# The final norm and store placed ahead of the branch on a further expert pass

### Which function is being tuned?

```python
def rmsnorm(x, g):
    xf = x.astype(jnp.float32)
    y = xf * lax.rsqrt(jnp.mean(xf * xf, axis=-1, keepdims=True) + EPS)
    return (y * g.astype(jnp.float32)).astype(x.dtype)

def reference(x, ...):
    for i in range(DEPTH):
        x = x + hybrid_mixer(rmsnorm(x, g_mix), ...)
        h = rmsnorm(x, ffn_norms[i])
        x = x + (swiglu(h, *ffn_params[i]) if i % 2 == 0 else moe_swiglu(h, *ffn_params[i]))
    return rmsnorm(x, final_norm)
```

### What does the change do?

The first pass is followed at once by a final norm and a store. Only then comes one branch; a second pass in it ends with a norm and a store of its own, and the branch on a third pass is nested in it. The largest count is read into the register ahead of the last expert on TensorE, VectorE and ScalarE. The norm is computed for each token half by itself: ScalarE squares and sums both halves, each half has its own root and Newton step, and ScalarE scales columns 0 to 511, VectorE columns 512 to 1023 of each half. The output lies in a slot of the weight ring, and the store has four transfers instead of two.

```diff
@@ -267,8 +267,10 @@
         gated_ready, spread_done, spread_ready = sem("gated_ready"), sem("spread_done"), sem("spread_ready")
         y_copied = sem("y_copied")
         out_by_act, out_by_dve, out_stored = sem("out_by_act"), sem("out_by_dve"), sem("out_stored")
+        squares_done = sem("squares_done")
+        final = raw[:, 0, :].rearrange("p (t d) -> p t d", t=TT)
         act_chain = sem("act_chain")
-        dve_chain, dve_chain_end = sem("dve_chain"), sem("dve_chain_end")
+        dve_chain = sem("dve_chain")
         dve_chain_pass = [sem(f"dve_chain_pass{i}") for i in range(1, PASSES)]
 
         def linker(eng, s):
@@ -424,17 +426,30 @@
                     for j, (kind, g, half) in enumerate(ffn_order()):
                         load(FFN0[1] + j, swiglu_src(kind, g, half, *ws), moe_trip(pass_no, e))
 
+            def store(pass_no):
+
+                for t in range(TT):
+                    for half in range(2):
+                        cols = slice(half * WIDE, (half + 1) * WIDE)
+                        sp.wait_ge(out_by_dve if half else out_by_act, TT * pass_no + t + 1)
+                        sp.dma_start(out[0, t * P:(t + 1) * P, cols], final[:, t, cols]).then_inc(out_stored, 16)
+
             experts(0)
             sp.wait_ge(counts_ready, 1)
             most = sp.value_load(counts[0:1, NE:NE + 1], min_val=0, max_val=S)
-            for pass_no in range(1, PASSES):
-                with sp.If(most > CAP * pass_no):
-                    experts(pass_no)
+            store(0)
+            with sp.If(most > CAP):
+                sp.wait_ge(out_stored, 32 * TT)
+                experts(1)
+                store(1)
+                sp.wait_ge(out_stored, 64 * TT)
+                with sp.If(most > 2 * CAP):
+                    experts(2)
+                    store(2)
+                    sp.wait_ge(out_stored, 96 * TT)
                     sp.nop()
-            for t in range(TT):
-                sp.wait_ge(out_by_dve if t else out_by_act, 1)
-                sp.dma_start(out[0, t * P:(t + 1) * P, :], h[:, t, :]).then_inc(out_stored, 16)
-            sp.wait_ge(out_stored, 16 * TT)
+                sp.nop()
+            sp.wait_ge(out_stored, 32 * TT)
 
 
         @block.gpsimd
@@ -472,7 +487,8 @@
             def root(norm_no, r):
 
                 act.wait_ge(var_ready, norm_no + 1)
-                link(act.activation(r, ss[:, 0:r.shape[1]], ACT.Ln))
+                of = ss[:, 0:r.shape[1]] if norm_no < 6 else ss[:, norm_no % TT:norm_no % TT + 1]
+                link(act.activation(r, of, ACT.Ln))
                 act.activation(r, r, ACT.Exp, scale=-0.5).then_inc(root_ready, 1)
 
             def mixer(layer):
@@ -618,6 +634,11 @@
                 if not last:
                     cut_hi(act, 2 * (FFN0[1] + PER_FFN) + CUT_SLOTS - 1, trip)
 
+            def most_tokens():
+
+                act.wait_ge(counts_ready, 1)
+                return act.value_load(counts[0:1, NE:NE + 1], min_val=0, max_val=S)
+
             def experts(pass_no):
                 if pass_no:
                     for m in range(CUT_SLOTS):
@@ -625,18 +646,33 @@
                 gathered_hi(moe_trip(pass_no, 0))
                 with act.Fori(0, NE - 1) as e:
                     expert(pass_no, e, False)
+                most = most_tokens() if not pass_no else None
                 expert(pass_no, NE - 1, True)
-
-            experts(0)
-            act.wait_ge(counts_ready, 1)
-            most = act.value_load(counts[0:1, NE:NE + 1], min_val=0, max_val=S)
-            for pass_no in range(1, PASSES):
-                with act.If(most > CAP * pass_no):
-                    experts(pass_no)
+                return most
+
+            def final_norm(pass_no):
+
+                for t in range(TT):
+                    act.wait_ge(scatter_added, 4 * (NE + 1) * (pass_no + 1) - (TT - 1 - t) * 2)
+                    act.activation(raw[:, 1, t * D:(t + 1) * D], x[:, t, :], ACT.Square, scale=D ** -0.5, accum_out=ss[:, t:t + 1]
+                                   ).then_inc(squares_done, 1)
+                for t in range(TT):
+                    root(6 + TT * pass_no + t, rstd_x[:, t:t + 1])
+                    act.wait_ge(rstd_ready, 7 + TT * pass_no + t)
+                    cols = slice(0, WIDE)
+                    act.activation(final[:, t, cols], final[:, t, cols], ACT.Copy, scale=rstd_x[:, t:t + 1]
+                                   ).then_inc(out_by_act, 1)
+
+            most = experts(0)
+            final_norm(0)
+            with act.If(most > CAP):
+                experts(1)
+                final_norm(1)
+                with act.If(most > 2 * CAP):
+                    experts(2)
+                    final_norm(2)
                     act.nop()
-            root(6, rstd_x)
-            act.wait_ge(rstd_ready, 7)
-            act.activation(h[:, 0, :], h[:, 0, :], ACT.Copy, scale=rstd_x[:, 0:1]).then_inc(out_by_act, 1)
+                act.nop()
 
 
         @block.vector
@@ -681,17 +717,24 @@
                     cut_lo(dve, m)
                 inverse_root(norm_no, rstd_x, link)
 
-            def final_norm(link):
-
-                for t in range(TT):
-                    sum_squares(t, link)
-                variance(6, TT)
+            def final_norm(pass_no, link):
+
                 g = await_gain(6)
                 for t in range(TT):
-                    link(dve.tensor_tensor(h[:, t, :], x[:, t, :], g, ALU.mult))
-                inverse_root(6, rstd_x, link)
-
-                dve.tensor_scalar(h[:, 1, :], h[:, 1, :], rstd_x[:, 1:2], None, ALU.mult).then_inc(out_by_dve, 1)
+                    link(dve.tensor_tensor(final[:, t, :], x[:, t, :], g, ALU.mult))
+                    dve.wait_ge(squares_done, TT * pass_no + t + 1)
+                    dve.tensor_scalar(ss[:, t:t + 1], ss[:, t:t + 1], EPS, None, ALU.add).then_inc(var_ready, 1)
+                for t in range(TT):
+                    dve.wait_ge(root_ready, 7 + TT * pass_no + t)
+                    r, n = rstd_x[:, t:t + 1], newton[:, t:t + 1]
+                    link(dve.tensor_tensor(n, r, r, ALU.mult))
+                    link(dve.tensor_tensor(n, n, ss[:, t:t + 1], ALU.mult))
+                    link(dve.tensor_scalar(n, n, -0.5, 1.5, ALU.mult, ALU.add))
+                    dve.tensor_tensor(r, r, n, ALU.mult).then_inc(rstd_ready, 1)
+                    dve.wait_ge(rstd_ready, 7 + TT * pass_no + t)
+                    cols = slice(WIDE, 2 * WIDE)
+                    dve.tensor_scalar(final[:, t, cols], final[:, t, cols], r, None, ALU.mult
+                                      ).then_inc(out_by_dve, 1)
 
             def copy_transposed(stage, banks=range(4)):
 
@@ -1030,18 +1073,26 @@
                     gates_and_counts()
                 with dve.Fori(0, NE - 1) as e:
                     expert(e, False)
+                most = None if pass_no else dve.value_load(counts[0:1, NE:NE + 1], min_val=0, max_val=S)
                 expert(NE - 1, True)
                 add_scattered((NE + 1) * pass_no + NE)
-
-            experts(0, link)
+                return most
+
+            most = experts(0, link)
             dve.wait_ge(scatter_added, 4 * (NE + 1))
-            most = dve.value_load(counts[0:1, NE:NE + 1], min_val=0, max_val=S)
-            for pass_no in range(1, PASSES):
-                with dve.If(most > CAP * pass_no):
-                    experts(pass_no, linker(dve, dve_chain_pass[pass_no - 1]))
-                    dve.wait_ge(scatter_added, 4 * (pass_no + 1) * (NE + 1))
+            final_norm(0, link)
+            with dve.If(most > CAP):
+                link_1 = linker(dve, dve_chain_pass[0])
+                experts(1, link_1)
+                dve.wait_ge(scatter_added, 8 * (NE + 1))
+                final_norm(1, link_1)
+                with dve.If(most > 2 * CAP):
+                    link_2 = linker(dve, dve_chain_pass[1])
+                    experts(2, link_2)
+                    dve.wait_ge(scatter_added, 12 * (NE + 1))
+                    final_norm(2, link_2)
                     dve.nop()
-            final_norm(linker(dve, dve_chain_end))
+                dve.nop()
 
 
         @block.tensor
@@ -1338,6 +1389,11 @@
                     behind[down_tile(NG - 2) + 1] = next_gather
                 swiglu(FFN0[1], trip, 1, hg_hi, hg_lo, bank[6:8], behind)
 
+            def most_tokens():
+
+                pe.wait_ge(counts_ready, 1)
+                return pe.value_load(counts[0:1, NE:NE + 1], min_val=0, max_val=S)
+
             def experts(pass_no):
                 pe.wait_ge(pick_ready, 2 * TT * pass_no + TT)
                 gather(0)
@@ -1345,17 +1401,19 @@
                 pe.wait_ge(pick_ready, 2 * TT * pass_no + 2 * TT)
                 with pe.Fori(0, NE - 1) as e:
                     expert(pass_no, e, False)
+                most = most_tokens() if not pass_no else None
                 expert(pass_no, NE - 1, True)
 
                 scatter((NE + 1) * pass_no + NE)
-
```

(14 more changed lines are left out.)

### Where does the old version spend its time?

How to read it: one execution, slowest core, us unless ns; L and a number is a source line. 1 busy time by engine, 2 the same in 40 slices (tenths; PEclk the granted TensorE clock), 3 DMA queues, 4 the chain that set the end, 5 groups by cost and what they waited for, 6 DMA issues and landing times.

```text
span 1657.2 us, 21156 instructions
## 1 busy us (share of the span) xinstructions
PE 1567.2 (95%) x7128; PEld 1198.3 (72%) x7128; DVE 1253.3 (76%) x1544; ACT 1057.1 (64%) x1258; POOL 18.8 (1%) x47
## 2 busy tenths in 40 slices
PE   5997999999899779999999999999999999999994
PEld 4776788887777657777777777777777777777772
DVE  5665654544566579889988988988998998998993
ACT  4553444444356347777777777777777777776772
POOL 0010000000001000000000000000000000000000
PEclk9997999999899779999999999999999999999998
DMA  9432555555333139999999999998998998998980
GB/s 324 142 123 64 190 179 179 190 189 178 105 129 109 64 115 332 372 335 330 366 334 332 364 350 322 363 368 301 363 367 300 372 361 301 370 363 305 367 316 28
DMA packets 197585, 437.75 MB, mean 264 GB/s; under 512 B 10132, under 2 KB 26516, under 8 KB 197396
## 3 DMA queue, kind: packets, MB, share of 16 engines
q1 hardware_dynamic: 196516, 433.31, 74.2%
q0 software_dynamic: 1008, 3.67, 0.6%
HBM read 435.91 MB, written 1.05 MB: 264 GB/s over the span
## 4 chain that ended last, share of the span: by engine, by line
PE 84%; DVE 7%; issue 4%; ACT 3%; DMA 1%; DVEq 0%; ACTq 0%; SPq 0%
PE bank L1070 26%; PE bank L1072 25%; PE bank L1071 25%; DVE w_lo L330 2%; PE bank L1306 2%; PE bank L1233 1%; ACT w_hi L325 1%; DVE x_res L1001 1%; DVE hid L776 1%; PE bank L1316 1%; PE bank L1167 1%; PE bank L1154 1%; PE bank L1153 1%; DMA const<-in_const 1%; PE bank L1056 1%
## 5 line engine op out<-in xcount | busy, mean ns | idle before, releaser
L330 DVE TENSOR_TENSOR w_lo<-raw,w_hi 128x1024 fp32r<-128x1024 f32 x820 | 989.6, 1223 | 242.2 <-ACT w_hi L325 228.2
L325 ACT CAST w_hi<-raw 128x1024 fp32r<-128x1024 f32 x820 | 854.5, 1051 | 399.2 <-PE bank L1072 395.7
L1070 PE MATMUL bank<-w_hi,hT_hi 128*112 128x512 f32 (+1 forms) x1376 | 560.7, 408 | 10.8 <-DVE hidT_lo L906 3.6
L1072 PE MATMUL bank<-w_hi,hT_lo 128*112 128x512 f32 (+1 forms) x1376 | 544.6, 396 | 0.0
L1071 PE MATMUL bank<-w_lo,hT_hi 128*112 128x512 f32 (+1 forms) x1376 | 544.1, 395 | 0.0
L1070 PEld LDWEIGHTS bank<-w_hi,hT_hi 128*112 128x112 f32 (+1 forms) x1376 | 248.4, 181 | 99.1 <-issue 17.5
L1072 PEld LDWEIGHTS bank<-w_hi,hT_lo 128*112 128x112 f32 (+1 forms) x1376 | 247.9, 180 | 72.7
L1071 PEld LDWEIGHTS bank<-w_lo,hT_hi 128*112 128x112 f32 (+1 forms) x1376 | 248.8, 181 | 66.9 <-issue 2.0
L1070 PE MATMUL bank<-w_hi,hidT_hi 128*112 128x512 f32 (+1 forms) x560 | 221.7, 396 | 4.1 <-DVE hidT_lo L906 4.1
L1072 PE MATMUL bank<-w_hi,hidT_lo 128*112 128x512 f32 (+1 forms) x560 | 221.5, 396 | 0.0
L1071 PE MATMUL bank<-w_lo,hidT_hi 128*112 128x512 f32 (+1 forms) x560 | 220.8, 394 | 0.0
(11 more groups left out here) (172 smaller groups left out, 758.9 us busy)
## 6 DMA issues: line engine op xcount, KB each, us to landing
raw<-in_l_we SPq DMA_DIRECT2D x336, 1024.0 KB, 5.2
raw<-in_l_w SPq DMA_DIRECT2D x42, 1024.0 KB, 5.1
raw<-in_l_w_in SPq DMA_DIRECT2D x32, 512.0 KB, 6.6
raw<-in_l_w_in SPq DMA_DIRECT2D x8, 1024.0 KB, 5.4
raw<-in_l_w_out SPq DMA_DIRECT2D x8, 1024.0 KB, 5.1
const<-in_const SPq DMA_DIRECT2D x1, 1168.5 KB, 9.1
x_res<-in_x SPq DMA_DIRECT2D x1, 1024.0 KB, 5.1
gain<-in_l_norm_mix POOLq DMA_DIRECT2D x2, 512.0 KB, 6.7
```

The source lines that it names most:

```text
L325: act.copy(w_hi[:, m % CUT_SLOTS, :], raw_half(m)).then_inc(hi_done, 1)
L330: dve.tensor_tensor(w_lo[:, m % CUT_SLOTS, :], raw_half(m), w_hi[:, m % CUT_SLOTS, :].bitcast(F32), ALU.subtract).then_inc(cut_done, 1)
L1070: pe.matmul(out, a_hi, hi, start=first, stop=False)
L1072: return pe.matmul(out, a_lo, hi, start=False, stop=last)
```

### How long did it take before?

| | before |
|---|---|
| time, median of 3 runs | 1657.91 us (1657.37 to 1660.15) |
| the profiled execution's own time, its span | 1658.99 us, 1657.2 us |
| granted TensorE clock, mean | 0.970 |
| TensorE busy | 1567.2 us (95%) |
| VectorE busy | 1253.3 us (76%) |
| ScalarE busy | 1057.1 us (64%) |
| chain that ended last, by engine | PE 84%, DVE 7%, issue 4%, ACT 3%, DMA 1% |

### What happened to the run time?

Change in run time: -0.25%.

The kernel with the change takes 1654.21 us (median of 10 runs, 1650.63 to 1655.53) against 1657.8 us before (10 runs, 1656.9 to 1660.15). The ratio is 0.9975 with a 95% interval of 0.9967 to 0.9983: 0.25% faster, 2.8 to 5.5 us. The profiled execution took 1655.53 us, with a span of 1653.6 us and a mean granted clock of 0.973. So it is the slowest of the ten, and its span must not be set against that of before as if it were typical.

The account below looks back on a forecast made before the run. TensorE sets the pace until the last expert, then an unoverlapped chain through VectorE and ScalarE; -8.4 + 3.1 is -5.3 us, about -4.8 with half the read's 0.9 us, giving 1653.2 us, range 1651.0 to 1656.4.

Parts of the forecast that it names:

- 8.4 us leave the path: Between VectorE's last addition and the final norm: 0.9 us of register read and two jumps, 3.86 and 3.46 us, go.
- The norm grows by some 3 us: In the final norm: ScalarE's squares and a root per half, 1.2 + 2 x 4.4 us, against 7.1 us before.
- The store lands as before, and the jump left hides beneath it: Behind the last multiply: store lands 3.1 us after issue, jump of about 3.9 us fits within 4.4 us, no change.
- The early read may hold TensorE up, half of 0.9 us counted: In TensorE's last expert: reading the count early may cost up to 0.9 us, of which half is counted.
- The sum: Over the whole tail: -8.4 + 3.1 is -5.3 us, about -4.8 us with half of the early read's 0.9 us.

### Why the prediction held, and which of its steps did not

The main cause of the measured gain, 1657.8 to 1654.21 us, is that VectorE no longer takes two jumps over unneeded passes between its last addition and the final norm. That idle time was 8.4 us before and 0.02 us after. With the order alone changed and the norm left as it was, the stretch from the last addition to the last multiply fell from 15.5 to 7.1 us, and the kernel took 1649.46 us. With the new norm alone it took 1659.99 us, no gain.

**8.4 us leave the path** held, as just shown. The prediction put 0.9 us of them down to reading the count and the rest to two jumps. With the read put back ahead of the norm, and the branches left behind it, the read still took 0.9 us, but most of it ran beneath the last addition; VectorE stood idle for 0.33 us, and the tail, the stretch from the last addition to the end, stayed at the 14.7 us of the whole change. So moving the branches is what counted, and a read that doesn't wait for the last addition need not be moved.

**The norm grows by some 3 us** held: 10.3 us against 7.1 us from the last addition, or from the end of the jumps, to the last multiply, for the named reason. (The parts of the forecast, 1.2 + 2 x 4.4 = 10.0 us, give 2.9 us, where its sum has 3.1; measured are 3.2.) Each half has its own root, ScalarE changes its table for Ln and for Exp, and four loads of 1.28 us stand one behind the other. With one root for both halves and all else of the change kept, the norm took 6.6 us and the kernel 1649.25 us. The Trainium skill, in "ScalarE activation tables: per-element evaluation and per-set limits", section "What a function is on this engine", says that functions in different table sets are one load of 1283 ns apart; the trace agrees, at 1.28 us for each of the four.

**The store lands as before, and the jump left hides beneath it**: this step failed, in both halves. The forecast was 3.1 us to land, with a jump of about 3.9 us inside the 4.4 us from the last multiply to the end. The transfers are half as large and landed in 2.2 us (median), so the store alone would end the span 3.1 us behind the last multiply; that is what it did with the branches and the passes left out. With the jump it took 4.4 us. SyncE, which issues the store, branches only behind its last issue, 1.0 us behind the last multiply, and its jump takes 3.0 us; it went on 1.0 us after the last transfer had landed. So the jump ends last, and the stretch is 1.3 us longer than without it, about what the smaller transfers gain. The two errors cancel: that this term of the sum, no change at the end, came out right is luck. With the order alone changed, and two transfers of the full size, the jump did hide: there SyncE went on when the last transfer landed, 4.3 us after its issue.

That the jump fetches code fits what the queues show: 6 packets of an instruction queue from 1640 us to the end with the whole change, three of them during SyncE's jump, and none from there on with the passes left out. The Trainium skill, in "Runtime: NRT & Kernel Launch", section "Instruction fetch mechanics", says that a taken branch beyond what has been fetched must wait for a DMA fetch of its target; the trace agrees with that, with 4 and 3 instruction packets within the 3.86 and 3.46 us of the two jumps of before.

**The early read may hold TensorE up, half of 0.9 us counted**: it does not. Between the same two of ScalarE's copies, the last expert took 124.77 us with the early read, 124.95 us before and 124.99 us with the read put back.

**The sum**: -8.4 + 3.2 + 0.0 is -5.2 us, which is the tail's measured change, 19.9 to 14.7 us. The prediction had -4.8 us with its half of the read. The timed gain is 4.1 us by the ratio (2.8 to 5.5 us), and its interval holds the 5.2 us. What may lie between, about 1 us, can't be told from the scatter: in the seven traces of the kernel before, the change and its five variants the last addition ends at anything from 1632.7 to 1639.3 us, a spread far above that. The granted TensorE clock differs along with the largest part of it (1 is its upper level, 2.4 GHz, and 0.5 its lower, 1.2 GHz). From 128 to 158 us its mean is 0.72 in the traces with the order alone changed and with the passes left out, whose last additions end first (1632.7 and 1635.1 us), and 0.66 in the other five; from 408 to 470 us it is 0.89 against 0.86. Whether the clock is the cause, and why it differs there, was not tried.

### What carries over to other kernels?

When work stands behind a branch that is rarely taken, look at the chain of waits ahead of that work: several microseconds of "issue" behind the branch mean that the jump is paid on the path, and doing the common case first takes it away. Behind the store a jump is cheaper but not free: look at what ends the span, compare the landing of the last transfer with the end, and remember that a smaller transfer hides less of the jump. And before splitting a short chain into halves over the same engine, count what each half repeats: here the second root, with two more table loads, gave back 3.7 us of the 8.4 us that the order had won. One root for both halves kept most of it, with a tail of 12.0 us instead of 14.7 us, and the norm left as it was did as well, with 12.2 us.

### What did the hardware show that was not expected?

- Behind the last store a jump still shows. From the last multiply to the end it was 3.1 us without a branch behind the store (in two kernels, with the passes left out and with the branches ahead of the norm), but 4.4 us with it. SyncE's jump starts only behind the last issue and took 2.9 to 3.4 us in the three traces in which it outlasted the store: with the whole change, with the late read and with one root for both halves.
- Where a jump runs beside the store, the last transfer landed later: 2.5 to 3.1 us after its issue for 256 KB in those three traces, against 2.3 us without a branch behind the store, and 4.3 us for 512 KB with the order alone changed, against 3.5 us before. Whether it is the fetch of the code that slows it was not tried; with one root the four transfers also lie closer together.
- ScalarE took the same two jumps faster than VectorE: in the kernel before 2.4 and 3.3 us, against 3.86 and 3.46 us. It stood idle for 5.5 us against 8.4 us also because its read ran beneath its last copies. Why its jumps are shorter was not tried.
- Reading one count from memory into a register takes VectorE 0.9 us. In straight code ahead of the wait for the last addition, with the branch on it only later, it left VectorE idle for 0.33 us.
